# Moving VectorE's copies of turned blocks ahead of its low parts, and the last projection tile ahead of the attention loop

### What is the reference?

```python
h = x @ w_in
q, k, v, f = jnp.split(h, [Q_COLS, Q_COLS + KV_COLS, Q_COLS + 2 * KV_COLS], axis=-1)
...
logits = jnp.einsum('bqkgd,bjkd->bkgqj', q_blk, k_blk) * scale + bias   # 128 queries, up to 3 key blocks of 128
logits = jnp.where(valid, logits, -jnp.inf)
m = jnp.maximum(jnp.max(logits, axis=-1), sink_f)
p = jnp.exp(logits - m[..., None])
probs = p / (jnp.sum(p, axis=-1) + jnp.exp(sink_f - m))[..., None]
out = jnp.einsum('bkgqj,bjkd->bqkgd', probs, v_blk)
...
mix = jnp.concatenate([rms_norm(attn, g_attn), rms_norm(four, g_four)], axis=-1) @ w_o
```

### Which lines change?

TensorE multiplies the second half of the last query tile, `project(11, 1)`, ahead of the loop and not in unit 1. ScalarE and VectorE take its high and low parts at the end of unit 0, where they stood in unit 1. In every unit VectorE's two copies of turned blocks (`probs_out`) come directly behind the logits and the low parts behind them, where the low parts stood between the logits and the copies.

```diff
@@ TensorE
             four_square_sums()
+            project(11, 1)
 
             for n in range(UNITS):
-                if n == 1:
-                    project(11, 1)
                 if n >= UNITS - 2:
@@ VectorE
                     if n + 2 < UNITS and j < 2:
                         logits(n + 2, j)
-                    if n == 1 and j == 1:
-                        proj_low(11)
                     if n + 2 < UNITS and j == 1:
                         logits(n + 2, 2)
                         logits(n + 2, 3)
-                    if j == 1 and n >= 5 and n % 2:
-                        attn_low((n - 5) // 2)
-                    if j == 1 and n - 1 in WO_UNITS:
-                        wo_low(0, WO_UNITS.index(n - 1))
                     if 1 <= j <= 2:
                         probs_out(n, j - 1)
+                if n == 0:
+                    proj_low(11)
+                if n >= 5 and n % 2:
+                    attn_low((n - 5) // 2)
+                if n - 1 in WO_UNITS:
+                    wo_low(0, WO_UNITS.index(n - 1))
@@ ScalarE
             for n in range(UNITS):
-                if n == 1:
-                    proj_high(11)
                 for j in range(GRP):
                     if n + 2 < UNITS:
                         exp(n + 2, j)
                     if j == 2 and len(key_blocks(unit(n)[0])) == 3:
                         probs_third(n)
+                if n == 0:
+                    proj_high(11)
```

### What does the profiler show before the change?

How to read it: one execution, slowest core, us unless ns; L and a number is a source line. 1 busy time by engine, 2 the same in 40 slices (tenths; PEclk the granted TensorE clock), 3 DMA queues, 4 the chain that set the end, 5 groups by cost and what they waited for, 6 DMA issues and landing times.

```text
span 961.6 us, 12084 instructions
## 1 busy us (share of the span) xinstructions
PE 944.0 (98%) x4402; PEld 773.6 (80%) x4402; DVE 786.2 (82%) x1147; ACT 471.7 (49%) x706; POOL 282.2 (29%) x257
## 2 busy tenths in 40 slices
PE   7999999999999999999999999999999999999996
PEld 6888887667888788888888888888888888888885
DVE  5666488987886899889798888898888699977798
ACT  5575467868014664554455445445545754333200
POOL 2300327993940000010010001100000199990032
PEclk9999999999999999999999999999999999999999
DMA  8245153928031136365555464654527886564212
GB/s 312 83 87 175 22 132 136 304 45 305 10 144 43 67 91 160 79 164 132 121 142 134 100 172 100 142 148 105 153 66 262 339 340 232 190 229 171 96 66 109
DMA packets 110811, 142.06 MB, mean 148 GB/s; under 512 B 21164, under 2 KB 72320, under 8 KB 110753
## 3 DMA queue, kind: packets, MB, share of 16 engines
q1 hardware_dynamic: 104352, 129.69, 40.6%
q0 software_dynamic: 5184, 9.44, 7.2%
q10 hardware_dynamic: 1216, 2.17, 0.7%
HBM read 112.18 MB, written 47.97 MB: 167 GB/s over the span
## 4 chain that ended last, share of the span: by engine, by line
PE 93%; DVE 4%; issue 2%; DMA 1%; ACT 0%; POOL 0%; SPq 0%; DVEq 0%
PE ps L792 28%; PE ps L794 28%; PE ps L793 28%; PE ps L1042 2%; PE ps L1021 2%; DVE bn L1301 1%; DVE acc L1862 1%; PE ps L998 1%; PE ps L1154 1%; PE ps L999 1%; DMA acc<-in_x_prompt 1%; PE ps L827 1%; DVE pT L1518 0%; DVE prob L1510 0%; DVE mv L1305 0%
## 5 line engine op out<-in xcount | busy, mean ns | idle before, releaser
L792 PE MATMUL ps<-db_hi,ga_hi 128*128 128x512 f32 x252 | 98.0, 389 | 0.0
L793 PE MATMUL ps<-db_lo,ga_hi 128*128 128x512 f32 x252 | 98.0, 389 | 0.0
L794 PE MATMUL ps<-db_hi,ga_lo 128*128 128x512 f32 x252 | 98.0, 389 | 0.0
L792 PE MATMUL ps<-x1h,wa_hi 128*128 128x512 f32 x192 | 75.6, 394 | 0.0
L794 PE MATMUL ps<-x1h,w_lo 128*128 128x512 f32 x192 | 74.8, 389 | 0.0
L2220 ACT ACTIVATE hc<-U,taps 128x512 f32<-128x512 f32 x60 | 48.7, 813 | 53.1 <-DVE U L1697 41.5
L793 PE MATMUL ps<-x1l,wa_hi 128*128 128x512 f32 x192 | 74.7, 389 | 0.0
L737 POOL TENSOR_TENSOR acc<-acc,gain_bc 128x1024 f32<-128x1024 f32 x12 | 40.5, 3374 | 84.6 <-ACT bias_bc L1912 84.6
L2225 ACT ACTIVATE hc<-hc 128x512 f32<-128x512 f32 x44 | 27.9, 633 | 71.3 <-DVE hc L1714 71.3
L1912 ACT ACTIVATE ga_hi<-ga_raw 128x1536 fp32r<-128x1536 f32 x21 | 31.3, 1490 | 62.0 <-DMA db_raw<-in_w_down 28.8
L1298 DVE TENSOR_TENSOR ga_lo<-ga_raw,ga_hi 128x1536 fp32r<-128x1536 f32 x21 | 48.5, 2310 | 9.9 <-ACT ga_hi L1912 9.9
(11 more groups left out here) (314 smaller groups left out, 2892.5 us busy)
## 6 DMA issues: line engine op xcount, KB each, us to landing
w_raw<-in_w_up SPq DMA_DIRECT2D x44, 512.0 KB, 4.9
ga_raw<-gs_scratch SPq DMA_DIRECT2D x21, 768.0 KB, 4.6
ts_scratch<-in_w_down SPq DMA_DIRECT2D x12, 768.0 KB, 14.9
gs_scratch<-gsum SPq DMA_DIRECT2D x9, 1024.0 KB, 4.5
db_raw<-ts_scratch SPq DMA_DIRECT2D x12, 768.0 KB, 6.2
db_raw<-in_w_down SPq DMA_DIRECT2D x9, 768.0 KB, 6.5
ts_scratch<-in_w_down POOLq DMA_DIRECT2D x18, 256.0 KB, 5.1
gs_scratch<-gated SPq DMA_DIRECT2D x9, 512.0 KB
```

What stands on the lines that cost most here:

```text
L792: pe.matmul(out, whi, xhi, start=start, stop=False, skip_group_check=onto)
L793: pe.matmul(out, whi, xlo, start=False, stop=False, skip_group_check=onto)
L794: return pe.matmul(out, wlo, xhi, start=False, stop=stop, skip_group_check=onto)
```

### How fast was the old version?

| | before |
|---|---|
| median of 3 runs | 962.49 us (962.41 to 963.23) |
| profiled execution's own time | 963.37 us |
| its span | 961.6 us |
| TensorE busy | 944.0 us, 98% of the span |
| VectorE busy | 786.2 us, 82% |
| ScalarE, GpSimd busy | 471.7 us, 282.2 us |
| chain that ended last | TensorE 93%, VectorE 4% |

### What was expected?

The prediction took TensorE as standing on nearly all of the chain that ended last. A 2.0 us delay less 0.5 us credit gave 1.5 us, so 962.5 + 1.5 = 964.0 us, range 962.4 to 965.2.

### Faster or slower?

About level: a run takes 0.41% more time than it did.

The kernel got slower: 966.62 us, median of 6 runs (965.44 to 967.31), against 962.45 us, median of 6 (961.58 to 963.23). The ratio is 1.0041, 95% interval 1.0028 to 1.0054. The profiled execution took 966.68 us, its span 964.9 us. The same 12,084 instructions run, and TensorE's busy time is 945.3 us against 944.0 us.

A forecast was written before the change was run, and what follows sets the result against it.

The forecast's parts named there:

- the path of the delay: Units 0 to 2: early tile delays unit 2's exponentials, ScalarE's copy, VectorE's low part, unit 1's copies, TensorE's turn; 1.9 to 2.0 us.
- the price of TensorE's wait: Unit 1: the time saved on TensorE by moving the tile is spent waiting, charged at its own length; 2.0 us of delay.
- packed to the end: Behind the delay in units 0 to 2, TensorE was claimed to have no gaps, so 1.5 us reaches the total time.
- the tile's 2.73 us: TensorE time of the last projection's second half (158.01 - 155.28), claimed to delay unit 2's scores, logits and exponentials by that much.
- is spent waiting: Unit 1: TensorE's time between 158.01 and the next unit's turn, saved by moving the tile, becomes waiting.
- the small credit for the copies: Turns' waits for VectorE's copies, 2.0 us together: 0.5 us credited on the two later ones, as scores soon wait for logits.
- The way that the prediction named for a faster kernel: Early projection only trades places with its wait and all three copy waits go, 2.0 us: 960.5 us; over 0.2% faster given 0.10.

### Why was the prediction wrong?

It forecast 964.0 us, a delay of 1.5 us, with a range of 962.4 to 965.2 us. Measured was 966.62 us, 4.17 us over before. The direction and the path of the delay were right. The step that failed is the price of TensorE's wait: the prediction let it cost its own length and no more, and it took TensorE as "packed to the end" behind it. Two terms were missing from the sum, the clock behind the wait and the last unit.

**The main cause is the projection tile moved ahead.** It makes TensorE's work 2.09 us later and, behind the wait that comes with that, puts TensorE at half its clock for a while, which costs another 1.6 us or so. With the tile moved alone the kernel took 966.62 us against 962.73 us before; with the copies moved alone it took 963.01 us, which is no difference that can be measured.

The figures below are read from traces, as times between instructions of TensorE that all kernels have. The first stretch runs from the square sums ahead of the attention loop to the first weighing of values, at the end of unit 2: 13.90 us before, 17.77 us after. Units 2 to 13 follow it, then units 14 and 15.

**Right: the path by which the early tile delays TensorE.** The prediction followed the tile's 2.73 us through unit 2's logits and exponentials, ScalarE's copy and VectorE's low part, and had unit 1's copies and unit 2's turn 1.9 to 2.0 us late. With TensorE's clock held up by extra transposes in its wait, the first stretch took 15.99 us: the order of the work costs 2.09 us. Of that, 0.77 us is VectorE standing (0.80 us in the trace) at the tile's low part until ScalarE has copied the high part: taking this wait away, by the low part behind two logits of unit 3 or by ScalarE's copy ahead of unit 2's exponentials, brought the stretch to 15.22 us each time. The other 1.32 us is the early tile itself: VectorE's logits of unit 2 start 2.8 us later, and of that little more than the 1.36 us in which VectorE idled in unit 1 before comes back. The Trainium skill, "PSUM — Partial Sum Buffer", section "Engine vs sequencer instructions", says that VectorE's queue is strict first in, first out; the trace agrees, since the first scores of unit 3 were in PSUM by 157.6 us and their logits began at 161.32 us, behind the low part.

**The step that failed: the clock, 1.78 us in the first stretch.** The prediction said that the time which unit 1 saves on TensorE "is spent waiting", and priced that waiting at its own length. The trace shows more. TensorE stood for 1.93 us in one piece, shortly after a break of 0.70 us; in that piece its granted clock fell to 0.50, which is 1.2 GHz, and stayed there for 6.8 us, so that four transposes took 1.09 us in place of 0.60 to 0.66. Filling that one break with 18 transposes that nobody reads kept the clock at 1.00 and brought 1.78 us back in the first stretch. Units 2 to 13 gave 0.21 us of it up again (45.18 us against 44.97), so the clock cost 1.57 us in the traces, and 1.5 us by the medians (965.08 us against 966.62). So the break was paid for a second time behind its end. The Trainium skill, "TensorE: Matmul & The Clock Gate", section "Part 1: The HAM clock gate", says that an idle TensorE is taken from 2.4 to 1.2 GHz; the rows agree in that the clock fell in or behind this break in each of the three traces that have it, and in none of the five others.

**Missing: unit 15, 0.85 us.** The prediction looked at the reversed order of copies and low parts only where copies had waited behind low parts, and put nothing for the end of the loop. In the last unit the copies wait 3.55 us for the last turns, and a low part that TensorE's last weighing needs now stands behind them. Putting that one low part back ahead of the copies took the time from 966.62 to 965.73 us, and units 14 and 15 from 17.81 to 17.01 us.

**Right: the small credit for the copies.** The prediction gave 0.5 us for copies directly behind the logits, on the ground that scores soon wait for logits instead. Units 2 to 13 are 0.48 us shorter after the change, 0.42 us with the copies moved alone and 0.27 us with the clock held up. Of a wait of 0.76 us for a copy in unit 6, 0.57 us came back as a wait of scores for logits. The reason was right; the 0.5 us were not worked out from rows, so that they came this close is in part luck.

The terms add up: 1.32 + 0.77 + 1.78 + 0.85 - 0.48 = 4.24 us. That they give the difference of the two traces follows from how the traces were divided; that the medians lie 4.17 us apart does not.

The way that the prediction named for a faster kernel, an early tile that merely trades places with its wait and all 2.0 us of waits for copies gone (960.5 us), did not happen in either half: the tile cost 2.09 us of order, and the copies gained under half a microsecond.

### What carries over to other kernels?

Work moved ahead of a software pipeline is not free because it is taken out of a later gap: it delays the first stage of every engine behind it, and the gap that it used to fill becomes idle time, which TensorE may pay for twice when its clock falls. So ask of each filler what stands in its old place once it is gone. And when the order within a unit is reversed for all units, read the first and the last unit by themselves: there the partner that was late in the middle is early, or the other way round.

### What did the runs show of the hardware?

One break of 1.93 us, with 0.70 us of idle time 1.4 us ahead of it, preceded every fall of TensorE's granted clock from 1.00 to 0.50 that was traced in these units. In the kernel before, waits of 0.85 and 0.73 us at the same place left it at 1.00 in the profiled execution, and so did breaks of 1.23 and 1.17 us in the kernels with the low part back in unit 1 and with the high part copied first. The fall does not always come inside the break: after the change it did, at about 161.3 us, while with the tile moved alone the clock was 1.00 until about 163.0 us, with matmuls running again since 161.46.

The price differs from trace to trace. With the same work in the first stretch, the half clock lasted 6.8 us after the change and cost 1.78 us there (17.77 against 15.99), while with one low part of unit 15 put back it lasted 3.4 us and cost 1.35 us (17.34). With the tile moved alone it lasted 6.8 us again, but later, and cost 1.67 us there (17.66) and about 1.0 us behind it.

The kernel before does not always keep its clock either: of its 21 executions on the second chip, 8 had a mean granted clock of 0.996 and took 963.1 to 964.1 us, the other 13 had 0.997 or 0.998 and took 961.2 to 962.5 us. On the first chip the two groups overlap (962.97 to 964.96 us and 961.69 to 963.31 us). With the break filled by transposes all 11 executions were at 0.997 or above. Where in the kernel those slower executions lost their clock was not traced. The mean clock does not explain every execution: one of the six of the changed kernel had 0.997, the others 0.994 or 0.995, and it took 966.55 us like them.
